# Hybrid encoder step on eight cores: plain fp32 products on the sample core, a new order of norm, splits, gates and loads on the prompt cores

## What was changed

On the sample core nothing of the projections is split: weights stay in `w_in`, whose ring grows from 6 to 12 tiles, and activations (`h`, `u`, `mem_h`) are one fp32 array. GpSimd has only two memsets left there.

On the prompt cores:

- tokens are loaded in quarters, with weight tiles between them; squares and sums go by quarter, scale, rounding and rest by block of 128 tokens;
- the memory tokens' gain is applied in the rounding on ScalarE and in the subtraction on VectorE, with no buffer between;
- VectorE takes the residuals of tiles 1, 3, 5, 7 and of all tiles from number 68 on (before: 1, 3, 5 and the odd ones from 69 on); its splits between the stages before head 0 are GpSimd's already and the calls go;
- the last group of values is projected after the memory attention instead of before it, and the memory gates' silu is computed during the group before it;
- the second half of the first two output tiles runs all but the last head's part first;
- three raw units (before two) are loaded during the heads, raw units get 17 buffers (before 14), and a raw unit waits only for what it overlays itself (before: all for the end of layer 1's memory values).

```diff
-            self.early_raw = [T_HEAD + 16, T_HEAD + 22] + [T_OUT0 + 2 * EARLY_OUT + 2 * i for i in range(1, 5)]
-            self.once = 2
+            self.early_raw = [T_HEAD + 14, T_HEAD + 18, T_HEAD + 22] + [T_OUT0 + 2 * EARLY_OUT + 2 * i for i in range(1, 5)]
+            self.raw_order = [("first", 0), ("first", 1), ("top", 0), ("h", 0), ("h", 1), ("h", 2), ("h", 3), ("u", 0), ("u", 1),
+                              ("u", 2), ("in", 2), ("hi", 2), ("in", 0), ("hi", 0), ("in", 1), ("hi", 1), ("v", 0)]
+            self.ring = RING
+            self.freed = {("u", 0): ("out", KT - 1), ("in", 2): ("mk", 1, MH - 1), ("in", 0): ("mv", 1, MT - 1, 0),
+                          ("in", 1): ("mv", 1, MT - 1, 1)}
-        self.vector_lo = [w for w in range(1, RING_TILES, 2) if w >= T_OUT0 + LEAD or w < (T_HEAD if past else RING)]
+        self.vector_lo = [] if past else [1, 3, 5, 7] + list(range(T_OUT0 + EARLY_OUT, RING_TILES))
@@ sync
+        load_mem_half(0)
+        load_mem_half(1)
         load_tile(0)
         load_tile(1)
+        load_x(0)
+        load_tile(2)
+        load_x(1)
         for dst, src in ((consts[:, :], a["consts"]), ...):
             sp.dma_start(dst, src).then_inc(S("consts_in"), 16)
-        sp.dma_start(x_tok[:, :, :], a["x"][:, :, 0:NK]).then_inc(S("x_in"), 16)
-        for w in range(2, LEAD):
-            load_tile(w)
+        load_tile(3)
+        load_tile(4)
+        load_tile(5)
+        load_x(2)
...
         for n in range(len(sh.early_raw), PAIRS):
-            if n >= sh.raw_ring + sh.once:
-                pair_used(sp, n - sh.raw_ring)
-            elif n == len(sh.early_raw):
-                projected(sp, ("mv", 1, MT - 1, 1))
+            if n >= len(w1):
+                pair_used(sp, before_in_slot(n))
+            elif sh.raw_order[n] in sh.freed:
+                projected(sp, sh.freed[sh.raw_order[n]])
             load_raw(n)
@@ tensor, project_pair
             s = weights(w)
+            if sh.past:
+                for k in ks:
+                    i = mm(out[:, 0:n], w_in[:, s, k, :], src[:, k0 + k, cols], first and k == 0)
+                if last:
+                    finish(i, name)
+                return i
             for k in ks:
                 mm(out[:, 0:2 * n].rearrange("p (c n) -> p c n", c=2), w_hi[:, s, k, :], src[:, k0 + k, :, cols], first and k == 0)
                 i = mm(out[:, 0:n], w_lo[:, s, k, :], src[:, k0 + k, 0, cols], False)
@@ tensor, values
             for k in range(KT):
+                if sh.past:
+                    i = mm(out, src[0][:, k, tok], w_in[:, s:s + 2, k, :], k == 0)
+                    continue
                 mm(out, src[0][:, k, tok], w_hi[:, s:s + 2, k, :], k == 0)
                 mm(out, src[0][:, k, tok], w_lo[:, s:s + 2, k, :], False)
                 i = mm(out, src[1][:, k, tok], w_hi[:, s:s + 2, k, :], False)
@@ tensor, before the heads
-        for g in range(V_EARLY, SBH // 2):
-            head_values(g)
+        head_values(V_EARLY)
         project_queries(0)
...
             last.then_inc(S("att_o"), 1)
+        head_values(V_EARLY + 1)
@@ tensor, output projection
+        last_head = SBH - 1 - KT
+        for m in range(2):
+            project_out0(m, 1, ks=[k for k in range(KT) if k != last_head], last=False)
         for m in range(KT):
-            for c in range(2):
-                if c or m >= EARLY_OUT:
-                    project_out0(m, c)
+            if m >= EARLY_OUT:
+                project_out0(m, 0)
+            project_out0(m, 1, ks=[last_head] if m < 2 else range(KT))
@@ scalar
+        def round_mem(l, half):
+            if sh.past:
+                return
+            act.wait_ge(S(f"mem_in{half}"), 16 * (l + 1))
+            for k in range(half * KT // 2, (half + 1) * KT // 2):
+                i = A(mh_hi[:, k, :], mt[:, k, :], ACT.Copy, scale=gains[:, 2, l, k:k + 1])
+            i.then_inc(S("tok_hi"), 1)
@@ vector
+        def mem_rest(l, half):
+            if sh.past:
...
+            dve.wait_ge(S("tok_hi"), sh.tok_lo_before[l] + half + 1)
+            for k in range(half * KT // 2, (half + 1) * KT // 2):
+                i = V.scalar_tensor_tensor(out=mh_lo[:, k, :], in0=mt[:, k, :], scalar=gains[:, 2, l, k:k + 1],
+                                           in1=mh_hi[:, k, :].bitcast(F32), op0=ALU.mult, op1=ALU.subtract)
+            i.then_inc(S("tok_lo"), 1)
+        def scale_block(t):
+            cols = slice(t * P, (t + 1) * P)
+            dst = h if sh.past else x_tok
+            for k in range(KT):
+                i = V.scalar_tensor_tensor(out=dst[:, k, cols], in0=x_tok[:, k, cols], scalar=gains[:, 0, 0, k:k + 1],
+                                           in1=ps[:, NORM_BANK, cols], op0=ALU.mult, op1=ALU.mult)
+            i.then_inc(S("tok_lo" if sh.past else "tok_scaled"), 1)
...
-        for g in range(V_EARLY, SBH // 2):
-            values_evac(g)
+        for t in range(max(sh.vblocks, MH)):
+            if t < sh.vblocks:
+                value_evac(V_EARLY, t)
+            mem_silu(t)
         query_evac(0)
...
         for m in range(KT):
             projected(dve, ("out", m))
...
-            if m in DURING_OUT:
+            if 0 < m < KT - 1:
                 for c in range(2):
-                    split_lo(T_OUT0 + 2 * EARLY_OUT + 2 * DURING_OUT.index(m) + c)
-            if m == 2:
-                gain_mem(2, 1)
+                    split_lo(T_OUT0 + 2 * EARLY_OUT + 2 * (m - 1) + c)
             if m == 4:
-                split_tokens(2, mh_lo, mem_gained, mh_hi)
+                mem_rest(1, 0)
+                mem_rest(1, 1)
```

More of the change, by code:

```diff
@@ L166, in projection_plan @@
     names += [("zm", m) for m in range(MH)] + [("qm", m) for m in range(MH)] + [("k", 0)]
-    names += [("v", g, t) for g in range(V_EARLY, SBH // 2) for t in range(sh.vblocks)] + [("q", 0)]
+    names += [("v", V_EARLY, t) for t in range(sh.vblocks)] + [("q", 0)] + [("v", V_EARLY + 1, t) for t in range(sh.vblocks)]
     for h in range(SBH):
@@ L455, in last_use @@
     def last_use(w):
+        if T_OUT0 <= w < T_MEM[1] and OUT0[w - T_OUT0][1] == 0:
+            return ("half", OUT0[w - T_OUT0][0])
         if w < T_V or T_MEM[1] <= w < T_V1:
@@ L489, in load_tile, with load_mem_half, load_x @@
         def load_tile(w):
[L490 to L496, removed]
+            sp.dma_start(w_in[:, w % sh.ring, :, :], a["weights"][w].rearrange("p (k n) -> p k n", k=KT)).then_inc(
+                S(f"w_in{w % sh.ring}"), 16)
+        def load_mem_half(half):
+            ks = slice(half * KT // 2, (half + 1) * KT // 2)
+            sp.dma_start(mt[:, ks, :], a["mem"][:, ks, :]).then_inc(S(f"mem_in{half}"), 16)
+        def load_x(q):
+            ks = slice(q * KT // 4, (q + 1) * KT // 4)
+            sp.dma_start(x_tok[:, ks, :], a["x"][:, ks, 0:NK]).then_inc(S(f"x_in{q}"), 16)
         sp.dma_start(gains[:, :, :, :], a["gains"].rearrange("p (c l k) -> p c l k", c=3, l=2)).then_inc(S("gains_in"), 16)
-        load_mem()
+        load_mem_half(0)
+        load_mem_half(1)
         load_tile(0)
         load_tile(1)
+        load_x(0)
+        load_tile(2)
+        load_x(1)
         for dst, src in ((consts[:, :], a["consts"]), (sink[:, :], a["sink"]), (bt[0:NBUCKET, :], a["buckets"]), (rb[0:NBUCKET, :], a["rel_bias"])):
             sp.dma_start(dst, src).then_inc(S("consts_in"), 16)
-        sp.dma_start(x_tok[:, :, :], a["x"][:, :, 0:NK]).then_inc(S("x_in"), 16)
-        for w in range(2, LEAD):
-            load_tile(w)
+        load_tile(3)
[3 more added lines that the diff above has]
+        if sh.past:
+            load_x(3)
+            for w in range(RING, sh.ring):
+                load_tile(w)
         def load_past_mem(l):
@@ L535, in load_raw @@
                 S(f"w1_in{s}"), 16)
-        for w in range(LEAD, RING_TILES):
-            if w == T_V:
+        for w in range(sh.ring, RING_TILES):
+            if w == T_V + sh.ring - 2:
                 sp.dma_start(mask_in[:, :], a["sb_mask"]).then_inc(S("masks_in"), 16)
@@ L541, in sync @@
                 sp.dma_start(x_res[:, :, :], a["x"][:, :, K0:NK]).then_inc(S("res_in"), 16)
[L542 to L547, removed]
+            use = last_use(w - sh.ring)
+            if use[0] == "half":
+                sp.wait_ge(S("half_used"), use[1] + 1)
+            else:
+                projected(sp, use)
             if w == sh.mem_again:
@@ L559, in sync @@
             load_tile(w)
-            if w == T_V + RING:
+            if w == RING and not sh.past:
+                load_x(3)
+            if w == T_V + sh.ring + 1:
                 sp.wait_ge(S("bias_sb"), 1)
                 sp.dma_start(a["bias_rows"], bias_rows[0:SWH, :]).then_inc(S("bias_out"), 16)
-            if w == T_HEAD + RING + 1:
+            if w == T_HEAD + sh.ring + 1:
                 sp.wait_ge(S("bias_out"), 16)
@@ L702, in mem_project @@
                 out = claim(name)
+                if sh.past:
+                    s = weights(T_MEM[l] + m)
```

(120 more changed lines are left out.)

264 lines of the change are left out of this document (147 added, 117 removed).

## The program it belongs to

```python
for i in range(2):
    h = rmsnorm(x, pre_norm[i])
    mk, mv = split(rmsnorm(mem, mem_norm[i]) @ w_mem_kv[i])      # 1024 x (512 + 512)
    q, k, v, qm, z = split(h @ w_in[i])                          # layer 0: 1024 x 7168, layer 1: 1024 x 4480
    o = stick_break(q, k, v) if i == 0 else window_attention(q, k, v, bias, sink)
    om = softmax(qm @ mk.T * 128 ** -0.5) @ mv                   # 4 heads
    x = x + rmsnorm((concat(o, om) * silu(z)) @ w_out[i], post_norm[i])   # 2048 x 1024
# stick_break: 12 heads of 128, a = exp(log_sigmoid(z) + suffix sum of log_sigmoid(-z))
```

## Baseline

| | |
|---|---|
| time, median of 3 runs | 512.62 us (512.41 to 514.4) |
| profiled execution | 516.17 us, span of its slowest core (core 3) 514.5 us |
| spans, cores 0 to 7 | 510.6, 504.2, 507.2, 514.5, 511.3, 506.7, 497.8, 509.3 us |
| granted TensorE clock, cores 0 to 7 | 0.958, 0.953, 0.957, 0.948, 0.954, 0.959, 0.956, 0.920 |
| core 3 busy | PE 445.4 us (87%), DVE 278.8, ACT 177.7, POOL 189.0 |
| core 3, granted clock by stage | 0.81 in 30 to 60 us, 1.00 in 60 to 120, 0.91 in 120 to 180, 1.00 in 180 to 300, 0.87 in 350 to 400, 0.91 in 425 to 515 |
| core 3, DMA share of 16 engines | 0.98 in 15 to 30 us, 0.45 in 240 to 300, 0.72 in 350 to 400, 0.33 in 400 to 425, 0.78 in 425 to 515 |
| chain of waits, core 3 | PE 62%, DMA 15%, DVE 11% |
| DMA, core 3 | 86.27 MB, mean 168 GB/s |

### Profiler output for the unedited kernel

One profiled execution on the slowest core, in us unless ns is written; L12 is line 12 of the kernel. 1 busy time (PEld: TensorE's weight loads), 2 busy tenths in 40 slices (PEclk: granted clock), 3 DMA queues, 4 the chain that ended last, 5 costly groups with the idle time before them and its releaser, 6 DMA issues.

```text
span 514.5 us, 8477 instructions; the slowest of 8 cores (497.8 to 514.5 us)
## 1 busy us (share of the span) xinstructions
PE 445.4 (87%) x3054; PEld 404.8 (79%) x3054; DVE 278.8 (54%) x467; ACT 177.7 (35%) x272; POOL 189.0 (37%) x79
## 2 busy tenths in 40 slices
PE   0773999996999799999999999989939999799960
PEld 0673999996799699999999999989939897466640
DVE  2796211149631756677776666674667913534312
ACT  2556022123310644544445554433363100223300
POOL 0159735447700755444445555553343000000000
PEclk9987899999799899999999999998978999989995
DMA  6983222269213653363533344468973069999931
GB/s 163 319 268 118 81 88 83 83 203 246 84 38 96 168 157 106 105 206 110 184 111 103 120 127 125 126 143 294 313 272 124 2 189 311 308 307 336 332 131 26
DMA packets 29536, 86.27 MB, mean 168 GB/s; under 512 B 5304, under 2 KB 9968, under 8 KB 29360
## 3 DMA queue, kind: packets, MB, share of 16 engines
q1 hardware_dynamic: 29488, 85.66, 53.9%
HBM read 82.18 MB, written 4.64 MB: 169 GB/s over the span
## 4 chain that ended last, share of the span: by engine, by line
PE 62%; DMA 15%; DVE 11%; SPq 5%; issue 4%; ACT 1%; POOL 0%; DVEq 0%; ACTq 0%; POOLq 0%
PE ps L653 61%; DMA prompt_w<-weights 9%; DMA prompt_w_in<-weights 3%; SPq L534 3%; DMA prompt_x_tok<-x 3%; DVE prompt_rstd L1251 2%; DVE prompt_u L1417 1%; DVE prompt_mem_silu L1374 1%; DVE prompt_sig L1372 1%; DVE prompt_mem_p L1373 1%; DVE prompt_mem_p L1372 1%; SPq L503 1%; PE ps L656 1%; DVE prompt_sig L1373 1%; DVE prompt_yT L1255 0%
## 5 line engine op out<-in xcount | busy, mean ns | idle before, releaser
L635 POOL TENSOR_TENSOR prompt_w_lo<-prompt_w_in,prompt_w_hi 128x1024 fp32r<-128x1024 f32 x75 | 188.8, 2541 | 210.2 <-ACT prompt_w_hi L1065 128.1
L653 PE MATMUL ps<-prompt_h,prompt_w_hi 128*128 128x384 f32 (+1 forms) x448 | 137.1, 379 | 4.2 <-DVE prompt_mem_q L1354 2.6
L1065 ACT ACTIVATE prompt_w_hi<-prompt_w_in 128x1024 fp32r<-128x1024 f32 x88 | 91.0, 1051 | 84.3 <-DMA prompt_w_in<-weights 84.1
L653 PE MATMUL ps<-prompt_h,prompt_w_lo 128*128 128x192 f32 (+1 forms) x352 | 102.5, 291 | 0.0
L653 PEld LDWEIGHTS ps<-prompt_h,prompt_w_hi 128*128 128x128 f32 x448 | 84.8, 192 | 12.3 <-issue 4.6
L653 PEld LDWEIGHTS ps<-prompt_h,prompt_w_lo 128*128 128x128 f32 x352 | 67.5, 192 | 4.5
L653 PE MATMUL ps<-prompt_w_hi,prompt_h 128*128 128x256 f32 x384 | 69.5, 283 | 0.0
L653 PEld LDWEIGHTS ps<-prompt_w_hi,prompt_h 128*128 128x128 f32 x384 | 60.0, 192 | 0.4 <-issue 0.4
L653 PE MATMUL ps<-prompt_w_lo,prompt_h 128*128 128x256 f32 x192 | 54.3, 283 | 0.0
L653 PE MATMUL ps<-prompt_u,prompt_w_hi 128*128 128x384 f32 x128 | 40.6, 385 | 11.2 <-DVE prompt_w_lo L1284 6.9
L653 PE MATMUL ps<-prompt_w,prompt_h 128*64 128x256 f32 (+4 forms) x320 | 37.4, 370 | 4.6 <-DMA prompt_w<-weights 4.5
(11 more groups left out here) (171 smaller groups left out, 696.0 us busy)
## 6 DMA issues: line engine op xcount, KB each, us to landing
prompt_w_in<-weights SPq DMA_DIRECT2D x88, 512.0 KB, 4.7
prompt_w<-weights SPq DMA_DIRECT2D x26, 1024.0 KB, 18.8
prompt_mem_tok<-mem SPq DMA_DIRECT2D x4, 512.0 KB, 6.6
prompt_x_tok<-x SPq DMA_DIRECT2D x1, 2048.0 KB, 14.6
bias_full<-bias_rows SPq DMA_DIRECT2D x1, 1152.0 KB
prompt_bias<-bias_full SPq DMA_DIRECT2D x2, 576.0 KB, 13.9
out_mk<-prompt_mem_kT SPq DMA_DIRECT2D x2, 512.0 KB, 13.3
out_mv<-prompt_mem_v SPq DMA_DIRECT2D x2, 512.0 KB, 15.0
```

Of the source, the lines that this page charges most:

```text
L635: G.tensor_tensor(w_lo[:, s, :, :], w_in[:, s, :, :], w_hi[:, s, :, :].bitcast(F32), ALU.subtract).then_inc(S("w_lo_done"), 1)
L653: return nc.tensor.matmul(out, lhs, rhs, start=start, stop=True, skip_group_check=True)
L1065: A(w_hi[:, w % RING, :, :], w_in[:, w % RING, :, :], ACT.Copy).then_inc(S("w_hi_done"), 1)
```

## Expected

It took core 3, the slowest, as the bound, through TensorE stalls at stage seams and late raw layer 1 weights. Terms summed to 30 us, 3 discounted: 512.6 - 27 gives 485.5 us, range 474 to 499.

## Measured

The edit saved 3.3% of the run time.

The kernel takes 496.07 us (median of 4 runs, 494.76 to 496.69) against 512.8 us; the ratio is 0.9665, with a 95% interval of 0.9635 to 0.9694. On the second and third chip, used for the experiments, the kernel before took 516.4 and 516.1 us, and the unchanged kernel after had the ratio 0.9674 (0.9635 to 0.9713) on the third. Runs in which the cores of a die were slower at a lower clock are left out of all times and ratios. The profiled execution took 496.46 us. Its spans, cores 0 to 7, are 491.5, 489.6, 491.3, 485.6, 492.3, 494.9, 481.7 and 474.3 us, with granted clocks of 0.962 to 0.974. The sample core's span became 35 us shorter (509.3 to 474.3), and it is now the first to end.

A forecast was written before the change was run, and what follows sets the result against it.

The forecast's parts named there:

- the value group ahead of head 0: Before head 0: the postponed value group covers TensorE's waits there; with some clock back, 9 us.
- The head of the kernel: Kernel start: tokens loaded in quarters with weight tiles between bring the values projection about 8 us earlier.
- Output projection and memory projection: After the output projection: the 6.9 us wait for VectorE's residual should halve, counted as 4 us.
- The tail: Layer 1's raw weights: loads released earlier and three more buffers fill a hole in DMA traffic, 9 us.
- The sample core: Sample core: 17 us dearer products against 20 us and more lost split waits, fewer load stalls; ends below 480 us.
- The rival: Sample core's fp32 products and earlier memory traffic outweigh gains, prompt cores stay weight-bound: 526 us; chance of slower 0.04.

## Afterwards

### Why the prediction held, and where the missing 10 us went

The forecast was 485.5 us with a range of 474 to 499; measured were 496.1. Direction and range held. The forecast gain was 27 us, and 16.7 came. One step of the forecast, the value group ahead of head 0, turned a gain into a loss.

**Main cause of the outcome.** The prompt cores win in four stages and lose in two. By the median of cores 0 to 6, the stage of layer 0's memory projection fell from 43.0 to 31.5 us. The stage from the first value product to head 0 fell from 114.5 to 107.9, the output projection from 52.7 to 44.0 and layer 1 from 86.2 to 79.9. Layer 1's memory projection rose from 25.8 to 31.4 and the twelve heads from 158.7 to 169.3. Those medians add to 33.1 us won and 16.2 lost, 16.9 net, beside the measured 16.7. The 10.6 us lost in the heads are about the whole gap: the other stages came to 27.5 us net, beside the 27 us forecast.

**The head of the kernel: right, and larger than forecast.** I put 8 us on loading tokens in quarters with weight tiles between. The first value product starts about 12 us earlier. Loading the tokens in one piece again, with all else new, cost 5.7 us in all and 7.9 us in that stage; the remaining 4 us come with the other edits there, which were not tried one by one. The granted clock on core 3 from 30 to 60 us rose from 0.81 to 1.00 of 2.4 GHz, TensorE being busy 26.2 of the 30 us instead of 19.8.

**Ahead of head 0: the waits went as forecast, the price was missed.** I counted 9 us for covering TensorE's waits by a postponed value group; that stage became 6.6 us shorter. What the forecast left out is what the postponed group does to the order of loads. The kernel writes the bias table out in full near the start of the heads, a 1152 KB copy from memory to memory. The weight tile issued behind it waits, in both kernels, for the keys of head 1, a product early in head 0. Before the change the copy went out 9.6 us ahead of head 0 on core 3, the tile followed 18 us behind it, and DMA had by then moved nothing for 5 us. The postponed group holds the copy back until head 0 has begun, so that the tile is issued 4 to 5 us behind it and lands late: 18.7 us on core 5 and 9.9 to 18.7 over the seven prompt cores, 10.3 to 23.2 on another chip, where the median tile takes about 5. ScalarE, which takes its work in the order of its program, stands for it 13.8 us ahead of the exponentials of a head, and TensorE waits 11.1 us (up to 15.3 on another chip). The clock sinks behind that wait (0.73 from 173 to 198 us on core 5), and the heads of that core grew by 12.4 us. The profile names the last step, VectorE's `sp_lo`, and not the load; only the chain of waits shows it.

Two runs tie the loss to the copy and to this order. With the copy alone moved 70 us forward the heads took 157.4 to 157.6 us on all prompt cores, but the tile behind it then took 22.0 us on core 1 and the stage ahead of head 0 grew to as much as 120 us. Putting the value group back, with everything else new, gave heads of 158.3 to 159.3 us and 490.8 us on a chip on which the kernel before took 516.4: a ratio of 0.947 (0.939 to 0.956) instead of 0.967 (0.964 to 0.971 for the unchanged kernel on another chip). That is 25.6 us won instead of 17.7. This part of the change is thus a loss of 1.5 to 2%, not a gain of 9 us, and it is the step of the prediction that failed.

The Trainium skill says in "DMA: Bandwidth & Descriptors", under "Queues, rings and completion order", that each DMA engine takes the descriptors of a ring in order. The late tile behind the copy fits that, but no run here shows the order on one engine. Nor is the copy alone the whole delay: in the kernel before, with little behind it, DMA was idle 12.7 us after its issue, while the tile of core 5 landed 23.5 us after it, with four more tiles and two stores issued in between. Why the copy is slow, and how the rest of the delay comes about, was not tried; its table is written in rows of 192 values, each starting one value earlier in its source than the row before.

**Output projection and memory projection: the sum nearly right, the split not.** I counted 4 us for halving a wait of 6.9 us, which is 3.5; measured is 3.1. The output projection won 8.7 and the memory projection lost 5.6. I first blamed VectorE, which takes all residuals there. With half of them back on GpSimd the memory projection stayed at 30.4 to 32.7 us and the output projection took 2 us more by the median (47.3 against 45.3 on another chip), so that is refuted. The loads are full at this point (0.98 of DMA's time and 327 GB/s from 345 to 370 us). With three of seven early raw units taken out the two stages together fell by about 4 us; but then layer 1 rose by 6 us and more, and the kernel became 5.3 us slower. The lost time is an advance payment.

**The tail: right in kind.** I counted 9 us for releasing raw weights as soon as their own place is free, and for three more buffers. Layer 1 fell by 6.3 us by the median, and by 0.8 to 8.9 us core by core. All cores now need 80 to 82 us, what the best one needed before. With the early releases undone and the 17 buffers kept, layer 1 took 96 to 101 us and the kernel 519.1, 20.8 us more, so the releases carry the effect, and the buffers without them are worse than the kernel before. There DMA got nothing for 23 us, and the bias table then stood behind eight units instead of two and landed last. What the releases bring with 14 buffers was not tried.

**The sample core: the result right, by more than its terms.** I forecast an end below 480 us; it ended at 474.3. The terms that I named, 17 us of dearer products against 20 us and more of lost waits, leave it near 506 us, so the figure was in part luck. The 128-column products in plain fp32 cost the same as split ones (233 and 230 ns from start to start). The memory projections, where one 256-column fp32 product replaces three, grew from 27.9 to 31.7 and from 24.0 to 28.2 us. The stages of values and of the output projection fell by 21.5 and 15.9 us. In these TensorE stood 1.6 us instead of 23.2, which is the forecast term. It was also busy 15.8 us less, while the granted clock rose from 0.80 and 0.84 to 1.00. That second part the forecast did not count.

The Trainium skill states in "FP8 and Floating Point Precision", under "TensorE Precision Notes", that true fp32 takes four passes. The trace agrees: a 128-column product takes two entries of 117 ns, 233 ns together, and if a pass takes one cycle a column, 128 columns at 2.4 GHz are 53 ns (an estimate), four of them 213.

This half of the change does nothing for the prompt cores. With the old sample core beside the new prompt cores these spanned 483 to 496 us as before, but the kernel took 507.6 us (two runs), because core 7 ended last at 504.9 and 507.1. Without it about half of the gain would not have been seen.

**The rival.** That the fp32 products would make the sample core last, at 526 us, was refuted by 474.3.

### What to carry to other kernels

Before work is moved to cover a wait, look at what frees a load's slot there and what the queue holds at that moment: an order that happens to keep a slow copy alone can be worth more than the wait that one sees (here 10.6 us against 6.6). A slow copy that sits in the loads' queue costs whoever comes behind it, so it belongs where the ring has slack of its own length, or in a gap that nobody can fill. When the slowest of several kinds of core is sped up, read where the next kind ends first, since here the sample core, left as it was, would have kept about half of the gain.

### What the hardware showed that I had not expected

Behind one 1152 KB copy from memory to memory a 512 KB load took 18.7 us on core 5, 22.8 us on core 3 of another chip and 22.0 us with the copy moved, against a median of 5.6 us for such a load on core 5. Cores that run the same program did not suffer alike: with the same order of issues the heads took 160 to 171 us, and with the copy moved the stage ahead of head 0 took 106 to 120 us. Core 6 lost least in these profiles, the load behind the copy taking 9.9 us there; for the others it changes from run to run, core 3 of the unchanged kernel spanning 480 to 493 us.
